# Weaving the first group of gate matmuls into retention and group norm, and moving retention's states ahead of attention

### What does this kernel compute?

```python
pl = split_cols(h_lat @ w_in); pc = split_cols(h_ctx @ w_in)   # 2560 mixer columns + 4*1024 gate columns
a_lat = chunk_mlp(...)                                          # branch 0
b_lat = window_attn_latent(...); c_lat = global_attn_latent(...)   # branches 1, 2
def step(state, inp):                                           # retention, forwards and backwards
    qc, kc, vc = inp                                            # chunks of 128 tokens
    qk = jnp.einsum('bhqd,bhkd->bhqk', qc, kc) * decay_in
    o = jnp.einsum('bhqk,bhkv->bhqv', qk, vc) + jnp.einsum('bhqd,bhdv->bhqv', qc * q_dec[..., None], state)
    state = chunk_dec * state + jnp.einsum('bhkd,bhkv->bhdv', kc * k_dec[..., None], vc)
    return state, o
d_lat = group_norm(ol_f + flip(ol_b), ret_gn) * jax.nn.silu(pl[10])   # branch 3
gates = jax.nn.sigmoid(pl[11].reshape(..., 4, D_MODEL))
acc = sum(gates[..., i, :] * (branches[i] @ w_branch[i]) for i in range(4))
m_lat = acc @ w_out
```

### What does the change do?

The key-value products are multiplied right after the first scores of attention; ScalarE copies them from PSUM (`psB`) to `stateF` and `stateB`, and VectorE makes the states from these copies behind the first two items of attention. The decayed keys are made after the rotation of the retention keys, during the mixer units. In retention each block's products are followed by a share of the first gate unit (16 pieces of three matmuls, shared among four or two blocks), in one set of PSUM banks instead of two; then branch 0 is turned, the other three gate units run, and branch 3 is turned. Group norm and the splits of the branches run on VectorE and ScalarE meanwhile, with the weight units 2 to 5 of the group split between them. The projection of branch 0 waits for the splits of branches 0 to 2, that of branch 3 for all. Several tiles move to other places in SBUF. The diff is cut: removed lines of the long functions (they stand above), counters, and unchanged lines are left out.

```diff
@@ -719,11 +720,19 @@
                                       rowsum[:, c:c + 1].broadcast_to([P, HD]), ident[:])
                     last.then_inc(values_ready, 1)
-                pe.wait_ge(head_placed, chunks_before(l, 1))
+                pe.wait_ge(head_placed, chunks_before(l, 2))
                 for pair in range(2):
                     scores(0, pair)
                 turn_rows(2 + 3 * l, 1, psB[:, 3])
-                pe.wait_ge(head_placed, chunks_before(l, 2))
+                pe.wait_ge(kdec_ready, l + 1)
+                for d, order in enumerate(((2, 3, 0), (3, 2, 1))):
+                    for step, b in enumerate(order):
+                        n = 3 * d + step
+                        for pair in range(2):
+                            last = mm(psB[:, n // 2, (n % 2) * 256 + pair * P:(n % 2) * 256 + (pair + 1) * P],
+                                      kdec[:, d, b, pair * P:(pair + 1) * P], mix[:, b, COL_RV + pair * P:COL_RV + (pair + 1) * P])
+                last.then_inc(kv_ready, 1)
+                pe.wait_ge(kv_copied, l + 1)
                 for n in range(final + 1):
                     if n:
                         values(n - 1)
@@ -741,45 +750,60 @@
                                 turn_chunk(l, 2, j, psA[:, j])
                 values(final)
...
+            def gate_pieces(l, T, first, n):
+                for p in range(first, first + n):
+                    u, (j, k) = p // PIECES, divmod(p % PIECES, KC)
+                    if p % PIECES == 0:
+                        arrived(first_group[l] + u)
+                        pe.wait_ge(gates_taken[l], u + 1)
+                    last = mm3(psA[:, 2 * (u % 2) + j, 0:T], w(u % 2, k * UC + j * P, P), h(k, 0, T), k == 0, k == KC - 1)
+                    if p % PIECES == PIECES - 1:
+                        last.then_inc(w_used, 1)
+            def turn_branch(l, br, T, banks):
+                for c in range(2):
+                    col = OUT_COLS[br] + c * P
+                    for b in range(T // P):
+                        last = nc.tensor.transpose(banks[:, c, b * P:(b + 1) * P], mix[:, b, col:col + P], ident[:])
+                    last.then_inc(br_turned[l], 1)
+            def retention(l, T):
                 pe.wait_ge(head_placed, chunks_before(l + 1, 0))
...
+                pe.wait_ge(attn_done, blocks_before(l + 1))
+                pe.wait_ge(states_ready, l + 1)
+                nb = blocks_of(l)
+                share = PIECES // nb
+                before = ((1, 2), (2, 1), (None, 0), (0, None))
+                for b in range(nb):
+                    if b:
+                        pe.wait_ge(qk_decayed, l * NBLK + b)
                     for pair in range(2):
                         for a in range(2):
                             rows = slice(a * HD, (a + 1) * HD)
...
+                            last = mm(psB[:, a, pair * P:(pair + 1) * P], turnedR[2 + pair][rows, b * P:(b + 1) * P],
                                       turnedR[pair][rows, b * P:(b + 1) * P])
...
+                    last.then_inc(qk_ready, 1)
+                    gate_pieces(l, T, b * share, share)
+                    pe.wait_ge(qk_decayed, l * NBLK + b + 1)
+                    if b:
+                        pe.wait_ge(ret_taken, l * NBLK + b)
                     for hd in range(NH):
...
+                        mm(psB[:, 2, hd * HD:(hd + 1) * HD], inside[:, b % 2, hd * P:(hd + 1) * P],
                            mix[:, b, COL_RV + hd * HD:COL_RV + (hd + 1) * HD])
                     for d, state in enumerate((stateF, stateB)):
                         if before[b][d] is not None:
                             for pair in range(2):
...
+                                last = mm(psB[:, 3, d * 256 + pair * P:d * 256 + (pair + 1) * P],
                                           turnedR[pair][:, b * P:(b + 1) * P], state[:, before[b][d], pair * P:(pair + 1) * P])
...
+                    last.then_inc(ret_ready, 1)
+                turn_branch(l, 0, T, psB[:, 0:2])
+                gate_pieces(l, T, PIECES, (NBR - 1) * PIECES)
+                pe.wait_ge(branches_ready, l + 1)
+                pe.wait_ge(gates_taken[l], NBR - 1 + 2)
+                turn_branch(l, 3, T, psA[:, 0:2])
             def feed_forward(k, chunks, T, at_unit, up_done, down_done, beside=False):
@@ -880,24 +904,11 @@
                 pe.wait_ge(mix_taken[l], MIX_UNITS + 2)
                 attention(l)
...
+                retention(l, T)
                 def two_groups(i, first):
...
+                    for j in range(NBR if first else 0, 2 * GROUP_UNITS):
                         g, u = divmod(j, GROUP_UNITS)
...
                         arrived(i * (2 * GROUP_UNITS) + (first_group[l] + j))
                         if u < NBR:
                             pe.wait_ge(gates_taken[l], i * (2 * NBR) + (g * NBR + u + 1))
@@ -906,6 +917,8 @@
...
                                 for br in range(NBR):
...
+                                    if first and (g, c) == (0, 0) and br in (0, 3):
+                                        pe.wait_ge(br_lo[l], 6 if br == 0 else KC)
...
@@ -1221,6 +1233,10 @@
...
+                act.wait_ge(kv_ready, l + 1)
+                kv = psB[:, 0:3, :].rearrange("p a n -> p (a n)")
+                f(stateF[:].rearrange("p s n -> p (s n)"), kv[:, 0:768], ACT.Copy)
+                f(stateB[:].rearrange("p s n -> p (s n)"), kv[:, 768:1536], ACT.Copy).then_inc(kv_copied, 1)
...
@@ -1275,18 +1291,25 @@
                         place_heads(l, 0 if u == TURN_B else 1, psB)
                 attention(l)
                 place_heads(l, 2, psA)
-                root(l * ROOTS + ROOT_GN, stat[:, 0, 0:T // P * NH])
+                def branch_his(chunks, banks):
+                    for k, c in enumerate(chunks):
+                        f(brhi[:, c, 0:T], banks[:, k, 0:T], ACT.Copy).then_inc(br_hi[l], 1)
+                act.wait_ge(attn_done, blocks_before(l + 1))
+                branch_his((2, 3, 4, 5), attnT)
                 def two_groups(i, first):
                     for j in range(2 * GROUP_UNITS):
                         g, u = divmod(j, GROUP_UNITS)
-                        if first and j == GATES_FIRST:
-                            act.wait_ge(branches_ready, l + 1)
-                            for k, c in enumerate((2, 3, 4, 5)):
-                                f(brhi[:, c, 0:T], attnT[:, k, 0:T], ACT.Copy).then_inc(br_hi[l], 1)
-                            for k, c in enumerate((0, 1, 6, 7)):
-                                act.wait_ge(br_turned[l], k + 1)
-                                f(brhi[:, c, 0:T], psA[:, k, 0:T], ACT.Copy).then_inc(br_hi[l], 1)
+                        if first and j == 1:
+                            root(l * ROOTS + ROOT_GN, stat[:, 0, 0:T // P * NH])
+                            act.wait_ge(br_turned[l], 2)
+                            branch_his((0, 1), psB)
+                        if first and j == NBR:
+                            act.wait_ge(br_turned[l], 4)
+                            branch_his((6, 7), psA)
                         next_hi(i * (2 * GROUP_UNITS) + (first_group[l] + j), j % 2)
                         if u == 0:
                             act.wait_ge(gates_used[l], i * 2 + (g + 1))
@@ -1636,46 +1659,45 @@
                     if n + 1 < len(items):
                         for pair in range(2):
                             maxima(n + 1, pair)
+                    if n < 2:
+                        next_states(l, n)
                 place_values(len(items) - 1)
+            def next_states(l, d):
+                state = (stateF, stateB)[d]
+                dve.wait_ge(kv_copied, l + 1)
+                all_ = state[:].rearrange("p s (c n) -> p (s c) n", c=2)
+                step(tt(all_, all_, halves[:].unsqueeze(1).broadcast_to([P, 6, P]), ALU.mult))
+                for n in (1, 2):
+                    for pair in range(2):
+                        new, old = (state[:, x, pair * P:(pair + 1) * P] for x in (n, n - 1))
+                        last = V.scalar_tensor_tensor(out=new, in0=old, scalar=cdec[:, l, d, pair:pair + 1], in1=new, op0=ALU.mult, op1=ALU.add)
+                    if n == 1:
+                        step(last)
+                if d == 1:
+                    last.then_inc(states_ready, 1)
+            def branch_los(l, T, chunks, banks, done):
+                for k, c in enumerate(chunks):
+                    dve.wait_ge(br_hi[l], done + k + 1)
+                    tt(brlo[:, c, 0:T], banks[:, k, 0:T], brhi[:, c, 0:T].bitcast(F32), ALU.subtract).then_inc(br_lo[l], 1)
             def retention(l):
                 nb = blocks_of(l)
...
                 def decayed(b):
...
+                    dve.wait_ge(qk_ready, l * NBLK + b + 1)
                     tt(inside[:, b % 2, :].rearrange("p (c a n) -> p c a n", c=2, a=2),
...
+                       psB[:, 0:2, 0:256].rearrange("p a (c n) -> p c a n", c=2),
```

(110 more changed lines are left out.)

### Where does the old version spend its time?

How to read it: one execution, slowest core, us unless ns; L and a number is a source line. 1 busy time by engine, 2 the same in 40 slices (tenths; PEclk the granted TensorE clock), 3 DMA queues, 4 the chain that set the end, 5 groups by cost and what they waited for, 6 DMA issues and landing times.

```text
span 1871.6 us, 29190 instructions
## 1 busy us (share of the span) xinstructions
PE 1758.4 (94%) x11162; PEld 1540.0 (82%) x11162; DVE 1089.9 (58%) x1527; ACT 827.5 (44%) x1116; POOL 24.8 (1%) x47
## 2 busy tenths in 40 slices
PE   6899888999989999999979878997999999999997
PEld 4788667888877887788768768997999999999996
DVE  2645553444435333333356555565688988988886
ACT  3422623222224332122343333434677777777773
POOL 0000000000000000000000000000000000000000
PEclk7899989999998999999989988997899999999998
DMA  7555102233232325632637303652799999999994
GB/s 298 184 210 195 54 1 68 91 102 101 91 90 93 109 73 186 191 90 74 218 123 238 118 1 97 186 175 77 258 326 331 353 311 323 352 314 321 340 331 159
DMA packets 288281, 339.24 MB, mean 181 GB/s; under 512 B 12960, under 2 KB 266424, under 8 KB 282048
## 3 DMA queue, kind: packets, MB, share of 16 engines
q1 hardware_dynamic: 280496, 295.24, 48.9%
q0 software_dynamic: 5920, 42.47, 6.1%
q10 hardware_dynamic: 1776, 0.27, 0.1%
HBM read 336.89 MB, written 1.05 MB: 181 GB/s over the span
## 4 chain that ended last, share of the span: by engine, by line
PE 90%; DVE 6%; ACT 2%; issue 1%; DMA 0%; SPq 0%; DVEq 0%; ACTq 0%
PE psA L570 67%; PE psB L570 21%; PE psB L700 1%; DVE wlo L1405 1%; ACT whi L1140 1%; PE psA L1027 1%; DVE hf L1504 1%; DVE tmp L1405 1%; DMA xrows<-ctx 0%; ACT L1140 0%; DVE brlo L1405 0%; DVE hlo L1517 0%; DVE negmax L1595 0%; PE psA L620 0%; PE psB L653 0%
## 5 line engine op out<-in xcount | busy, mean ns | idle before, releaser
L1405 DVE TENSOR_TENSOR wlo<-raw,whi 128x1024 fp32r<-128x1024 f32 x212 | 250.2, 1222 | 543.9 <-ACT whi L1140 543.6
L1140 ACT ACTIVATE whi<-raw 128x1024 fp32r<-128x1024 f32 x212 | 212.9, 1052 | 619.0 <-PE psA L570 568.5
L1405 DVE TENSOR_TENSOR elo<-eraw,ehi 128x1024 fp32r<-128x1024 f32 x336 | 398.2, 1221 | 78.5 <-ACT ehi L1140 77.2
L1140 ACT ACTIVATE ehi<-eraw 128x1024 fp32r<-128x1024 f32 x336 | 342.6, 1055 | 109.9 <-PE psB L570 65.9
L570 PE MATMUL psA<-hhi,whi 128*128 128x512 f32 (+1 forms) x864 | 313.3, 363 | 12.0 <-DVE brlo L1405 5.9
L570 PE MATMUL psA<-hlo,whi 128*128 128x512 f32 (+1 forms) x864 | 312.4, 362 | 0.0
L570 PE MATMUL psA<-hhi,wlo 128*128 128x512 f32 (+1 forms) x864 | 312.1, 361 | 0.0
L570 PE MATMUL psA<-ehi,ghi 128*128 128x256 f32 x896 | 258.2, 288 | 0.4 <-ACT glo L1140 0.4
L570 PE MATMUL psA<-ehi,glo 128*128 128x256 f32 x896 | 254.6, 284 | 0.0
L570 PE MATMUL psA<-elo,ghi 128*128 128x256 f32 x896 | 254.6, 284 | 0.0
L570 PEld LDWEIGHTS psA<-hhi,whi 128*128 128x128 f32 x864 | 166.2, 192 | 37.2 <-DVE brlo L1405 6.4
(11 more groups left out here) (241 smaller groups left out, 2498.8 us busy)
## 6 DMA issues: line engine op xcount, KB each, us to landing
eraw<-moe_w SPq DMA_DIRECT2D x336, 512.0 KB, 5.3
raw<-w_in SPq DMA_DIRECT2D x104, 512.0 KB, 4.7
raw<-ffn_w SPq DMA_DIRECT2D x60, 512.0 KB, 4.4
modmix<-w_mod POOLq DMA_DIRECT2D x24, 1024.0 KB, 6.0
modffn<-w_mod POOLq DMA_DIRECT2D x16, 1024.0 KB, 6.1
modfirst<-w_mod SPq DMA_DIRECT2D x8, 1024.0 KB, 17.1
raw<-w_branch SPq DMA_DIRECT2D x16, 512.0 KB, 4.5
raw<-w_out SPq DMA_DIRECT2D x16, 512.0 KB, 4.4
```

The lines of the kernel that those rows point to most:

```text
L1140: return nc.scalar.activation(out, in_, func, **k)
L1405: return V.tensor_tensor(out, a, b, op)
```

### What were the times without the change?

| | before |
|---|---|
| median of 3 runs | 1871.94 us (1867.26 to 1872.78) |
| the profiled execution's own time | 1873.39 us |
| its span | 1871.6 us |
| TensorE matmuls busy | 1758.4 us (94%) |
| VectorE busy | 1089.9 us (58%) |
| ScalarE busy | 827.5 us (44%) |
| chain that ended last | PE 90%, DVE 6%, ACT 2%, issue 1% |
| mean granted TensorE clock | 0.953 |

### Did it help?

The kernel now needs 2.3% less time.

The changed kernel takes 1829.36 us (median of 4 runs, 1827.97 to 1838.05) against 1872.36 us: a ratio of 0.9772, 95% interval 0.9748 to 0.9796.

The account below looks back on a forecast made before the run. TensorE was taken as held by VectorE and by order, not its own work. Per layer 20.5 us gained less 8 us given back, 2 x (20.5 - 8) = 25 us, less 1 for the clock: 1848 us, range 1840 to 1859.

Parts of the forecast that it names:

- 20.5 us off behind attention: Last attention value to last gate unit of the first group: 20.5 us less per layer, to 58 to 59 and 35 to 36 us.
- 8 us at attention's start: Start of attention, each layer: 8 us given back for key-value products, ScalarE copies, a table load and delay by the states.
- 1 us more for the clock: New wait at attention's start: the clock still falls there, taking 1 us from the 25 us gain over both layers.
- 11 us of retention products: Layer 0 behind attention: retention products need about 11 us of TensorE, read at clock 0.81; layer 1's two blocks 6 us.
- 4.2 us of key-value products: Key-value products, moved to attention's start: still 4.2 us per layer, as read in the profile before.
- layer 1's four gate units at 23 us: Layer 1 behind attention: the four gate units have half the columns and take 23 us.
- 1.5 us of waits in layer 0 and 5 us in layer 1: Waits left behind attention: perhaps 1.5 us in layer 0; 5 us in layer 1 for fourth unit's and last branch's splits.
- The transposes, 2 and 1 us in the forecast: Transposes in the stretch behind attention: about 2 us in layer 0 and 1 us in layer 1.
- The parts: Attention's start: products 4.2 us, two ScalarE copies about 1.7, perhaps a table load 1.3, states delaying VectorE 1.
- The feared loss: Rival: VectorE's single order holds gates and first projection 13 us or more per layer; about 1878 us; chance of slower 0.03.

### Why was the prediction wrong in size?

The forecast was 1848 us, 24 us less than before; the kernel takes 1829.4 us, 43 us less. The direction and the mechanism (waits at the start of retention and ahead of the branch splits go) were right. The size was not.

**The main cause.** The change removes waits of TensorE, and TensorE then also keeps its higher clock. Over the two stretches from attention's first scores to the end of the first group's projections, the mean of two profiles fell from 241.5 to 199.5 us. Standing still fell by 21.7 us (35.6 to 13.9). The same 1395 matmul records fell by 20.3 us (205.9 to 185.6 us); one pair of profiles gives 14.8 and the other 25.7, as the kernel before varies between executions. That the clock is a cause and not a companion is shown by the kernel before with 52 useless matmuls per layer in its waits: it took 1858.0 us instead of 1872.2, though it had some 23.6 us more to compute.

**The step that failed: the sizes of gain and price.** In each layer the forecast took 20.5 us off behind attention and added 8 us at attention's start; over both layers it took off 1 us more for the clock. In the first pair of profiles the work behind attention got 24.7 and 25.0 us shorter, and attention got 4.8 and 5.6 us longer, with the loss of clock at its new wait inside (its old matmul records were busy 0.3 and 0.7 us longer). That is 15.3 us of the missing 19. Against it, 2.1 us were lost in the first group's projections (10.88 to 11.98 us, and 7.13 to 8.12), which the sum did not have: they now hold the turn of the last branch, and in layer 1 a wait of 1.7 us for its splits where 1.0 us stood before. The two stretches thus give 37.1 us in this pair. The remaining 6 us up to 43 lie outside them or between executions.

**What was wrong in these sizes is in part the clock.** I noted "some of it slowed" and then carried 11 us of retention products and 4.2 us of key-value products, as read at granted clocks of 0.81 and 0.67, into the new order. With the first gate unit taken out from between them, the products of retention were busy for 9.6 us in layer 0 and 5.0 in layer 1 (11 and 6 forecast), at clock 1.00; the key-value products took 2.84 us in layer 0 and 3.52 in layer 1. That is about 4.5 us of the miss. The only term that the forecast gave the clock was a loss, yet it had much of the clock's gain in it without saying so: it set layer 1's four gate units at 23 us, where they took 27.6 before (13.27 and 14.33 us for two each). The right question was not only which waits vanish but at which clock the work beside them runs. The Trainium skill describes such a case in "TensorE: Matmul & The Clock Gate", section "HAM oscillation — how this bites in real kernels": in its example a wait between tiles lets the clock fall, and the next tile starts slow. The traces here agree in part: after a wait of 3.7 us for the decayed keys the products ran at 0.67, and at 1.00 with the wait filled; but in a second profile of the kernel before, layer 1's ran at 1.00 (2.96 us) after the same wait.

**The stretch behind attention: 20.5 us less per layer forecast, 24.7 and 25.0 measured** (79.05 to 54.35 us, and 56.07 to 31.10). I had allowed 1.5 us of waits in layer 0 and 5 us in layer 1; TensorE stood still for 0.1 and 2.1 us. A wait of 1.0 us at the start of retention lies almost wholly ahead of this stretch. Layer 1 has 1.9 us for the fourth unit's split, as forecast in kind; the 1.7 us for the last branch split came too, but behind the four units. The transposes, 2 and 1 us in the forecast, are 0.87 us in layer 0, as the last branch is turned behind the four units. The rest is in the products. The start of the sum was one execution: in the second profile of the kernel before the same two parts took 88.2 and 54.0 us, against 54.3 and 31.1 in the changed kernel's second.

**The price at attention's start: 8 us per layer forecast, 4.8 and 5.6 us measured** (50.38 to 55.20 us, and 33.98 to 39.60). The parts came as listed, most of them smaller. The timeline of the changed kernel (start us, us, what):

```profile
200.35 0.81 ACT L1152 ACTIVATE stateF<-psB 128x768 f32<-128x768 f32 x1 [6.99 <-PE psB L571]
201.06 0.81 ACT L1152 ACTIVATE stateB<-psB 128x768 f32<-128x768 f32 x1
201.88 1.28 ACT L1152 ACT_TABLE_LOAD   x1
203.18 0.69 ACT L1152 ACTIVATE expS<-psA,negmax 128x512 f32<-128x512 f32 x1
```

The two copies take 1.5 us and the table load stands behind them, in the way of the first exponential. The Trainium skill gives 1283 ns for such a load ("ScalarE: Activation LUTs", section "What ACT_TABLE_LOAD costs"); the trace agrees with 1.28 us. But the products took 2.84 us in layer 0 and 3.52 in layer 1 instead of 4.2, they overlap VectorE's maxima, which were needed anyway, and a wait of 2.2 us that stood at this place before is absorbed. Behind the first item attention keeps its old pace, states included (4.6 us late there, 4.8 at its end).

**The other side.** The feared loss, VectorE's queue holding the gates for 13 us or more in each layer, did not come: 3.6 us of such waits stand in layer 1. Waiting for that queue is dear where it happens: with only the third and fourth unit put behind the branch splits again, TensorE waited for it behind the second unit, and the kernel took 1848.3 us, 11.5 us more of waits and 5.9 us more of slower matmuls.

**Which part brought what.** Putting only the key-value products and states back behind attention cost 13.7 us (1843.1 us), of which 10.9 lie in the stretches. Putting two gate units behind the splits cost 18.9 us. Taking the first gate unit out of retention's blocks cost nothing (1828.0 us): with the states ready, the blocks stand still for only 0.7 us in layer 0. Before the change, once the states were there, they and the wait behind them held only 1.2 us of standing still, and 1.8 in layer 1. Most of what they lost in length is busy time, 11.9 to 9.6 us in layer 0 and 8.2 to 5.0 in layer 1, as the granted clock rose from 0.77 and 0.60 to 1.00.

**What stays open.** Outside the two stretches the first pair of profiles differs by 8 us: 5.8 in the start, where the two profiles of the old kernel alone differ by 3.3, and 1.3 in 96 matmuls at the router's end (14.46 and 13.15 us), again at another clock (0.79 and 0.88). Neither is bound to the change. The old kernel with useless matmuls in its waits has 57.1 us at the start and 13.2 at the router; the changed kernel with its products behind attention again has 57.1 and 14.4. What decides between the two was not tried.

### What carries over to other kernels?

Where TensorE waits, read the granted clock of the work around the wait before you price it: moving that work next to dense matmuls wins the wait and the slow work too, here 14.8 and 25.7 us in two pairs of profiles beside 22.3 and 21.1 us of waits. Test it cheaply by filling the waits with products that nobody reads; if the kernel gets faster, the clock is part of the price. And read how long TensorE really stands still in a place before you weave work into it: retention's blocks took 13.0 us in layer 0 here, but only 1.2 us of that was standing still. So undo the parts of a large reordering one by one before carrying the complicated one along.

### What did the runs show of the hardware?

I had not expected useless work to pay for itself: some 23.6 us of added matmuls made the kernel 14 us faster. Nor had I expected one program's executions to differ by 9 us in one stretch through the granted clock alone (busy 122.6 and 132.1 us for the same matmuls, clock 0.93 and 0.84). And the clock does not only fall in waits. In layer 1 of the filled kernel, two gate units ran without a pause for 13.25 us at clock 0.87, right behind a stretch at 1.00:

```profile
1096.14:1113.18 17.04, 14.02 (x97) 1.00 0.01 1
1113.18:1126.43 13.25, 13.25 (x97) 0.87 0.15 41
1126.43:1132.92 6.49, 6.49 (x34) 1.00 0.65 191
```

The changed kernel has no such fall there (1.00 from 1080.64 to 1119.86). What brings it about was not tried.
